# S5 batches of a decoder step on eight cores: partner state by a permutation matmul, Toeplitz in four strips, and u units, tables and modulation moved earlier

## The chip, the cores and the metric

The kernel runs on all 8 cores of one Trainium2 chip (trn2). Every core executes the same program on its own copy of the prompt and on one of eight samples, and writes its share of the rows. The metric is the device time of the slowest core in microseconds, and runs are compared by their median. A core has five engines that work from queues of their own: TensorE (PE, with its weight loads PEld), VectorE (DVE), ScalarE (ACT), GpSimd (POOL) and SyncE (SP), whose queue issues the weight transfers. They meet at semaphores.

## What is computed

Two layers of a decoder: the first mixes by an RWKV7 scan (8 heads) and an S5 state space model (32 groups of 16 channels, 64 complex states), the second by differential attention. The prompt has 1024 rows, a sample 4. The part that matters here is S5:

```python
ar, ai = mag * jnp.cos(li * dt), mag * jnp.sin(li * dt)
...
bu_re = jnp.einsum('btgn,gpn->btgp', uf, bb_re)
bu_im = jnp.einsum('btgn,gpn->btgp', uf, bb_im)
...
A_re, A_im, H_re, H_im = lax.associative_scan(_complex_affine_combine, (a_re, a_im, bu_re, bu_im), axis=1)
hr = H_re + A_re * h0r - A_im * h0i
hi = H_im + A_re * h0i + A_im * h0r
y = (jnp.einsum('btgp,gnp->btgn', hr, W['s5_c_re']) - jnp.einsum('btgp,gnp->btgn', hi, W['s5_c_im']) + W['s5_d'] * uf)
y = jax.nn.gelu(y).reshape(B_, T, D_B)
out = y * jax.nn.sigmoid(y @ W['s5_w_glu'] + W['s5_b_glu'])
```

u is `h @ w_in_ab` in its last 512 columns. Each layer also has modulation vectors `mod = silu(c) @ w_ada + b_ada`.

## The kernel before

Activations lie feature-major on 128 partitions, 1028 columns (1024 prompt rows and 4 sample rows). Weights stream through a ring of four slots of 1 MB (`weight_stream`, `slot_of`, `weights` on SP): an item can be loaded only when PE has used the item that lay in its slot before (`last_in_slot`, the step "weights_used"), and SP issues items strictly in order.

Each engine's program is written out by hand, in order. The RWKV part is a table of slots (`slots()`): each slot runs scan stages, a preparation, a "post" step and the fill-in matmuls of a plan. The last half's post steps (mean, center, square, var, spread, log, exp, norm, gate, out) stand alone at the end, one after the other, on PE, DVE and ACT; after them "rwkv_done" is signalled. Then PE runs:

- 14 transposes of the shift rows, which ACT copies out (`shout`), and two POOL transfers;
- 18 u units: for each of two 256-column weight blocks, 8 units of 128 rows (every eighth row) and one of the sample rows, each 8 matmuls over k. ACT copies each to `U`. Between them PE turns small tables (`s5_turned`, `crow_turned`) and DVE builds the S5 tables from lambda, dt and B (powers, rotation angles);
- five modulation strips (`ada`, items 40 to 44 of 48): `strip_sums` puts 8 products into four 32-row strips, ACT copies the row, `strip_turn` turns it to columns;
- 128 one-column matmuls for the sample's inputs (`us_turned`);
- four batches q of 8 groups (`tensor_s5`, `vector_s5`): `turn_inputs` transposes U; `toeplitz` makes the 128x128 response of a chunk of 8 rows by 16 channels (8 products per group); `turn_x` and `turn_y` transpose the input matrices ABx and ABy; `left` multiplies both with the inputs into banks 0 to 3 (bx) and 4 to 7 (by); DVE rotates them by tables COS and SIN into G1 and G2, scans both over 128 chunks, rotates back into `Hs`, and signals "h_states"; `outputs` adds the Toeplitz part and the state part; ACT applies gelu and PE turns the result into `yT`;
- three more strips (45 to 47) beside the scans of the last batch;
- GLU: four output tiles of 24 matmuls (`ptile`), ACT's sigmoid, DVE's product;
- w_out as high and low parts (`split_item`): ACT casts a weight block to `w_hi` and DVE makes `w_lo` (`split_weights`).

G2 is what G1 becomes when real and imaginary halves change places with a sign: states lie as 64 real over 64 imaginary partitions. In ACT's program the cast of the first w_out block stands ahead of the GLU sigmoids, and that order is left as it is by the change:

```python
for k in range(4):
    split_y(k)
split_weights(AT_OUT[0])
for ft in range(4):
    n, s = next_set()
    ac.wait_ge(*when("set_done", n))
```

Of the kernel before, what the change touches and what calls it, by code (L numbers as in the profile page):

```python
# [25 lines left out]
ALU = mybir.AluOpType  # L26
# [138 lines left out]
def weight_stream(w):  # L165
# [24 lines left out]
    items += dense(w_in, 0, 1792, 2) + [ada[n] for n in ADA_S5] + [[(w["s5_w_glu"], 0, 512)]]  # L190
# [25 lines left out]
    "s5": "shift_turned shout_ready u_done u_copied s5_turned crow_turned crow_copied ut_turned ut_copied toeplitz by_used etx_turned rotated tm_made us_turned us_saved ut_zero "  # L216
# [88 lines left out]
U_UNITS = 2 * U_HALF  # L305

# [96 lines left out]
class Memory:  # L403


    def __init__(self, nc, ctx):
# [73 lines left out]
        self.Z = r.take(2, 3, T)  # L480
        self.lora, self.sgd = r.take(T), r.take(T)
# [47 lines left out]
        r = Region(self.xbuf, KT * T)  # L529
        self.U = r.take(N_G, L8, G_CH)  # L530
        self.yT = r.take(4, T)
# [6 lines left out]
        self.FC, self.FS = r.take(N_G, 8), r.take(N_G, 8)  # L538
        r.at = 6144
        self.BX, self.BY, self.CX, self.CY = (r.take(N_G, G_CH) for _ in range(4))  # L540
        self.h0 = r.take(2, NB, N_G)
        self.h4, self.hfin = r.take(NB, N_G), r.take(N_G)
        self.c = {name: r.take(N_G) for name in S5_ROWS}
        self.s5rows = r.take(4, P)
        self.rows2 = r.take(4, P)
        self.Hs = r.take(8, NC8 + 1)
        r.at = BIG + 3 * T
        self.sT = r.take(T)
        self.BBp = r.take(8, 15, G_CH)
        self.shout = self.BBp.rearrange("p a b c -> p (a b c)")[0:ND, 0:ZT * P]  # L550
        self.COS, self.carry = r.take(8, P), r.take(8, P)
        self.SIN = self.sT[:, 0:1024].rearrange("p (g c) -> p g c", g=8)
        r = Region(self.hbuf, KT * T)
        self.UT = [r.take(8, UW), work[:, 8 * P:8 * P + 8 * UW].rearrange("p (g c) -> p g c", g=8)]
        self.CAp, self.ABx, self.ABy = r.take(8, 16, G_CH), r.take(8, L8, G_CH), r.take(8, L8, G_CH)
        self.q1, self.us = r.take(8, G_CH), r.take(2, N_G)
# [4 lines left out]
        self.ETy, self.G1, self.G2, self.q3 = (r.take(8, P) for _ in range(4))  # L561
# [129 lines left out]
def gpsimd_program(nc, block, led, m, a, o):  # L691
# [3 lines left out]
    def _(pool):  # L695
# [50 lines left out]
        dma(m.SOUT[:, 1, :].rearrange("p (h k) -> p h k", k=C64), a["state_wkv"][0].rearrange("h v k -> v h k"), ("s0_in",))  # L746
        pool.wait_ge(*when("few_out_copied"))
# [4 lines left out]
        for h in range(2):  # L752
            dma(m.s5rows[0:32, 0, 64 * h:64 * h + 64], a["s5_lam_re"], ("s5_in",))
            dma(m.s5rows[0:32, 1, 64 * h:64 * h + 64], a["s5_lam_im"], ("s5_in",))
# [3 lines left out]
        dma(m.c["LOGDT"], a["s5_log_dt"].rearrange("(o g) -> o g", o=1).to_broadcast([P, N_G]), ("s5_in",))  # L758
        dma(m.s5rows[0:32, 2, 0:16], a["s5_d"], ("s5_in",))
# [23 lines left out]
        pool.wait_ge(*when("u_copied", U_UNITS - 1))  # L783
# [41 lines left out]
def tensor_program(nc, block, led, m):  # L825
# [4 lines left out]
    def _(pe):  # L830
# [208 lines left out]
        free_banks()  # L1039
        for s, old, new, prep, post, step in slots():  # L1040
# [6 lines left out]
            fill(PLAN.get(s, ()))  # L1047
        pe.wait_ge(*when("few_out_copied"))
# [5 lines left out]
        for k in range(ZT):  # L1054
            last = tr(banks[0:ND, k // 4, (k % 4) * P:(k % 4) * P + P], m.lastz[:, k, :])
        last.then_inc(*sig("pe", ("shift_turned",)))


        pe.wait_ge(*when("shout_ready"))
        for half in range(2):  # L1060
            n = AT_U + half
            pe.wait_ge(*when("weights_in", n))
            for q in range(U_HALF):
                i = half * U_HALF + q
                if i >= 4:
                    pe.wait_ge(*when("u_copied", i - 4))
                if q < 8:
                    out, cols = banks[:, i % 4, 0:256], slice(q, TP, L8)
                else:
                    out, cols = banks[0:NS, i % 4, 0:256], slice(TP, T)  # L1070
                for k in range(KT):
                    last = mm(out, m.hT[:, k, cols], m.wblock(n)[:, k, :], k == 0, k == KT - 1)
                last.then_inc(*sig("pe", ("u_done", i), *([("weights_used", n)] if q == U_HALF - 1 else [])))
                if i == 5:
                    pe.wait_ge(*when("s5_in"))
                    pe.wait_ge(*when("d_rows"))
                    for r in range(3):
                        last = tr(banks[:, 6, r * 32:r * 32 + 32], m.s5rows[0:32, r, :])
                    last.then_inc(*sig("pe", ("s5_turned",)))
                if 8 <= i < 18:  # L1080
                    k = i - 8
                    pe.wait_ge(*when("crow_in", k))
                    if k >= 2:
                        pe.wait_ge(*when("crow_copied", k - 2))
                    n_rows = P if k < 8 else N_G
                    tr(banks[:, 4 + k % 2, 0:n_rows], m.rows2[0:n_rows, k % 4, :]).then_inc(*sig("pe", ("crow_turned", k)))

        tensor_s5(pe, led, m, mm, tr, ada)
# [3 lines left out]
        pe.wait_ge(*when("mod_biased", N_ADA - 1))  # L1092
        tr(banks[0:N_G, 7, 0:P], m.h4[:, 0, :])
        tr(banks[0:N_G, 7, P:2 * P], m.hfin).then_inc(*sig("pe", ("s5_states_turned",)))
# [393 lines left out]
def tensor_s5(pe, led, m, mm, tr, ada):  # L1488
# [9 lines left out]
    def turn_inputs(q):  # L1498

        if q:  # L1500
            pe.wait_ge(*when("rotated", q - 1))
# [4 lines left out]
    def toeplitz(q):  # L1506


        if q:
            pe.wait_ge(*when("by_used", q - 1))  # L1510
# [10 lines left out]
    def turn_matrix(q, step, src):  # L1521

        for gg in range(8):
            last = tr(banks[:, 6 + gg // 4, (gg % 4) * P:(gg % 4) * P + P], src[:, gg, :, :].rearrange("p j n -> p (j n)"))
        last.then_inc(*sig("pe", (step, q)))

    def turn_x(q):
        pe.wait_ge(*when("input_powers", q))
        turn_matrix(q, "etx_turned", m.ABx)

    def turn_y(q):

        pe.wait_ge(*when("etx_copied", q))
# [1651 lines left out]
```

## Time and profile before

| | |
|---|---|
| median of 3 runs | 2572.53 us (2571.22 to 2641.77) |
| the profiled execution, its own time | 2570.54 us |
| its span, slowest core | 2568.8 us (cores 2548.2 to 2568.8) |
| PE busy | 2243.1 us (87%) |
| DVE busy | 1210.7 us (47%) |
| ACT busy | 714.7 us (28%) |
| chain that ended last | PE 74%, DVE 14%, ACT 6%, DMA 2% |

The span is the time from the first to the last instruction of a core; the run's time is a little longer. Times in the trace are microseconds from the span's start. An engine is busy while it executes; register and semaphore instructions are not counted. PEclk is the share of full clock that PE was granted in a stretch, 0.5 or 1.0 at any moment (1.2 or 2.4 GHz), so that values between are means. A matmul on float32 shows as two records. Line 832 is the helper of all matmuls, 836 of all transposes, 1699 of DVE's two-operand operations, 1705 of its three-operand ones, 2589 and 2592 are ACT's activation and copy.

### The profile page before, as it was taken

To read this page: it belongs to the slowest core of one execution; us is meant where nothing else is said; L and a number is where in the kernel's file an instruction comes from. 1 tells how busy PE (TensorE), PEld (TensorE's weight loads), DVE (VectorE), ACT (ScalarE), POOL (GpSimd) and SP (SyncE) were. 2 spreads that over 40 slices of the span, in tenths; PEclk is the share of its full clock that TensorE was granted. 3 is DMA by queue.
4 is the path that set the end of the run, shared out by engine and by line. 5 is a ranking of instruction groups with operands and counts; after the bars stand their busy time and mean duration, and the time that the engine had idled before them with its cause. 6 is when DMAs were issued, how large, how long until landed. Compare 5 with 4: busy or idle time off the path is not lost.

```text
span 2568.8 us, 45458 instructions; the slowest of 8 cores (2548.2 to 2568.8 us)
## 1 busy us (share of the span) xinstructions
PE 2243.1 (87%) x19549; PEld 1929.2 (75%) x19549; DVE 1210.7 (47%) x2263; ACT 714.7 (28%) x1282; POOL 71.2 (3%) x128
## 2 busy tenths in 40 slices
PE   4889998888888888689799999999999799867696
PEld 2555665656666786569799999999999798745696
DVE  3225554556652678733445445455455710162311
ACT  3433442434432212131521121111212611141101
POOL 1000000000002100000000000000000000003000
PEclk8798898989887978889899999999999899988798
DMA  7310210303332300111111101111111011215694
GB/s 236 104 33 18 74 36 18 108 18 117 100 102 49 88 33 1 33 67 66 33 50 36 64 33 50 50 34 66 33 50 50 17 34 33 90 51 197 194 278 135
DMA packets 150284, 185.08 MB, mean 72 GB/s; under 512 B 4426, under 2 KB 138961, under 8 KB 149828
## 3 DMA queue, kind: packets, MB, share of 16 engines
q1 hardware_dynamic: 142568, 161.54, 20.1%
q0 software_dynamic: 6624, 19.99, 2.4%
q8 instruction: 155, 2.54, 0.4%
q10 hardware_dynamic: 892, 0.65, 0.1%
q14 instruction: 45, 0.37, 0.1%
HBM read 176.01 MB, written 6.14 MB: 71 GB/s over the span
## 4 chain that ended last, share of the span: by engine, by line
PE 74%; DVE 14%; ACT 6%; issue 3%; DMA 2%; ACTq 0%; POOL 0%; SPq 0%; DVEq 0%; another core or an unknown queue 0%; POOLq 0%
PE banks L832 71%; PE banks L836 3%; DVE x_buffer L1705 3%; DVE work L1699 2%; DVE mix_buffer L1699 2%; DVE w_lo L1699 1%; DMA weight_ring<-in_w_ada 1%; ACT work L2589 1%; DVE h_buffer L1699 1%; ACT L2589 1%; ACT x_buffer L2589 1%; DVE work L1705 1%; ACT work L2592 1%; ACT h_buffer L2589 1%; DMA weight_ring<-in_diff_w_qkv 1%
## 5 line engine op out<-in xcount | busy, mean ns | idle before, releaser
L1705 DVE SCALAR_TENSOR_TENSOR x_buffer<-banks,modT,x_buffer 128x684 f32<-128x684 f32 (+2 forms) x408 | 234.5, 575 | 135.9 <-PE banks L832 124.2
L832 PE MATMUL banks<-h_hi,w_hi 128*128 128x342 f32 (+1 forms) x1152 | 246.7, 323 | 22.4 <-DVE h_lo L1699 19.6
L832 PE MATMUL banks<-h_lo,w_hi 128*128 128x342 f32 (+1 forms) x1152 | 246.0, 322 | 0.0
L832 PE MATMUL banks<-h_hi,w_lo 128*128 128x342 f32 (+1 forms) x1152 | 245.9, 322 | 0.0
L832 PE MATMUL banks<-h_buffer,weight_ring 128*128 128x342 f32 (+1 forms) x672 | 233.2, 482 | 13.6 <-ACT h_buffer L2589 7.4
L832 PE MATMUL banks<-work 64*64 64x64 f32 (+7 forms) x3152 | 209.1, 262 | 31.8 <-ACT x_buffer L2589 7.6
L1699 DVE TENSOR_TENSOR work<-work 128x64 f32<-128x64 f32 (+6 forms) x183 | 102.3, 559 | 269.3 <-ACT work L2589 264.1
L832 PEld LDWEIGHTS banks<-h_hi,w_hi 128*128 128x128 f32 x1152 | 195.4, 190 | 25.7 <-issue 25.7
L832 PEld LDWEIGHTS banks<-work 64*64 64x64 f32 (+6 forms) x3152 | 144.6, 144 | 86.4 <-issue 31.9
L832 PEld LDWEIGHTS banks<-h_hi,w_lo 128*128 128x128 f32 x1152 | 195.7, 190 | 0.0
L832 PEld LDWEIGHTS banks<-h_lo,w_hi 128*128 128x128 f32 x1152 | 195.4, 190 | 0.0
L832 PEld LDWEIGHTS banks<-h_buffer,weight_ring 128*128 128x128 f32 x672 | 124.0, 197 | 78.5 <-issue 28.5
L832 PE MATMUL banks<-hidden_hi,w_hi 128*128 128x342 f32 (+1 forms) x768 | 164.5, 322 | 6.9 <-DVE x_buffer L1705 6.9
L832 PE MATMUL banks<-hidden_lo,w_hi 128*128 128x342 f32 (+1 forms) x768 | 163.6, 321 | 0.0
L832 PE MATMUL banks<-hidden_hi,w_lo 128*128 128x342 f32 (+1 forms) x768 | 162.8, 320 | 0.0
L2592 ACT CAST w_hi<-weight_ring 128x2048 fp32r<-128x2048 f32 x44 | 84.0, 1908 | 277.9 <-PE banks L832 267.7
L2589 ACT ACTIVATE work<-banks 128x684 f32<-128x684 f32 (+5 forms) x118 | 59.6, 505 | 361.6 <-PE banks L832 358.5
L1699 DVE TENSOR_TENSOR w_lo<-weight_ring,w_hi 128x2048 fp32r<-128x2048 f32 x44 | 100.9, 2293 | 117.3 <-ACT w_hi L2592 116.7
L2592 ACT COPY work<-banks 128x128 f32<-128x128 f32 (+8 forms) x222 | 75.8, 341 | 265.0 <-PE banks L832 159.8
L832 PEld LDWEIGHTS banks<-hidden_hi,w_hi 128*128 128x128 f32 x768 | 128.2, 189 | 11.5 <-DVE x_buffer L1705 11.3
L832 PEld LDWEIGHTS banks<-hidden_hi,w_lo 128*128 128x128 f32 x768 | 130.4, 189 | 0.0
L832 PEld LDWEIGHTS banks<-hidden_lo,w_hi 128*128 128x128 f32 x768 | 129.5, 188 | 0.0
(290 smaller groups left out, 3432.0 us busy)
## 6 DMA issues: line engine op xcount, KB each, us to landing
weight_ring<-in_w_ada SPq DMA_DIRECT2D x48, 1024.0 KB, 6.2
weight_ring<-in_w_up SPq DMA_DIRECT2D x32, 1024.0 KB, 6.0
weight_ring<-in_w_down SPq DMA_DIRECT2D x32, 1024.0 KB, 5.1
weight_ring<-in_diff_w_qkv SPq DMA_DIRECT2D x12, 1024.0 KB, 5.0
weight_ring<-in_w_out SPq DMA_DIRECT2D x8, 1024.0 KB, 8.8
weight_ring<-in_w_in_ab SPq DMA_DIRECT2D x12, 512.0 KB, 6.4
x_spill<-x_buffer SPq DMA_DIRECT2D x1, 4112.0 KB, 22.0
x_buffer<-x_spill SPq DMA_DIRECT2D x1, 4112.0 KB, 14.6
```

The source lines that it names most:

```text
L832: return nc.tensor.matmul(out, lhsT, rhs, start=start, stop=stop)
L836: return nc.tensor.transpose(out, in_, m.ident[0:k, 0:k])
L1699: do(v.tensor_tensor(out, x, y, op), *steps)
L1705: do(v.scalar_tensor_tensor(out=out, in0=x, scalar=s, in1=y, op0=o1, op1=o2), *steps)
L2589: do(nc.scalar.activation(out, x, f, bias=bias, scale=scale, **kw), *steps)
L2592: do(nc.scalar.copy(out, x), *steps)
```

## The change

- **Order of weights.** The ring now holds u block 0, strips 40 and 41, u block 1, strips 42 to 47, GLU.
- **u units.** Units 0, 1 and 2 follow the last half's mean, var and gate sums on PE; ACT copies two of them inside its post steps. In each block the sample unit comes first. The other 15 units run as before, and between them now lie the shift turns (after unit 4), the ten row turns (units 6 to 15), strips 40 to 44 (after units 5, 7, 12, 14, 16, turned one unit later) and the 128 one-column matmuls (after unit 15).
- **POOL.** Loads of lambda, log_dt and d move ahead (d now broadcast by the transfer); after rwkv_done only B is loaded, and a signed permutation `perm` is made.
- **DVE.** Tables follow the tail at once; powers of batch 0 and rotation tables of batches 0 to 2 are made ahead of the batches, those of batch 3 in batch 0. ABy is not made.
- **Toeplitz.** Each product is 32 columns of weights into one of four row strips; even and odd rows accumulate.
- **Partner.** `turn_y` multiplies ABx by `perm`; G2 and its scan go, and `pair_up` multiplies the scanned G1 by `perm` on PE into banks 6 and 7, in two halves, behind toeplitz(q+1); DVE reads the result there.
- **Strips 45 to 47** follow GLU tiles 1, 2 and 3 (counted from 0), sums and turn together.
- Buffers move accordingly.

```diff
-AT_U = AT_IN + 1 + 2 * N_PAIR + ADA_S5[0] - ADA_FIRST
-AT_ADA_S5 = AT_U + 2
-AT_GLU = AT_ADA_S5 + len(ADA_S5)
+AT_U0 = AT_IN + 1 + 2 * N_PAIR + ADA_S5[0] - ADA_FIRST
+AT_U = (AT_U0, AT_U0 + 3)
+AT_ADA_S5 = [AT_U0 + 1, AT_U0 + 2] + [AT_U0 + 4 + i for i in range(len(ADA_S5) - 2)]
+AT_GLU = AT_ADA_S5[-1] + 1
...
+U_ORDER = [(half, q) for half in range(2) for q in (L8, *range(L8))]
+U_IN_POST = {"mean": 0, "var": 1, "gate": 2}
+U_COPY_IN_POST = {"var": 0, "exp": 1}
+U_SHIFT, U_CROW, U_ADA, U_US = 4, 6, (5, 7, 12, 14, 16), 15
...
+            if post and post[0] == N_HALF - 1 and post[1] in U_IN_POST:
+                u_unit(U_IN_POST[post[1]])
...
+        for i in range(len(U_IN_POST), U_UNITS):
+            u_unit(i)
+            if i == U_SHIFT:
+                pe.wait_ge(*when("rwkv_done"))
+                pe.wait_ge(*when("states_copied"))
+                pe.wait_ge(*when("angles"))
+                for k in range(ZT):
+                    last = tr(banks[0:ND, 4 + k // 4, (k % 4) * P:(k % 4) * P + P], m.lastz[:, k, :])
...
+            if i - 1 in U_ADA:
+                n = ADA_S5[U_ADA.index(i - 1)]
+                strip_turn(n, 6 + n % 2)
+            if i in U_ADA:
+                n = ADA_S5[U_ADA.index(i)]
+                pe.wait_ge(*when("weights_in", at_ada(n)))
...
+                strip_sums(n, 6 + n % 2)
...
             ptile(lambda k: w[:, k, ft * P:ft * P + P], lambda k: m.yT[:, k, :], kts=4,
                   used=AT_GLU if ft == 3 else None)
+            if ft:
+                n = ADA_S5[ADA_S5_FIRST + ft - 1]
+                pe.wait_ge(*when("weights_in", at_ada(n)))
+                pe.wait_ge(*(when("mod_biased", n - 1) if ft > 1 else when("sfin_rows", 1)))
+                strip_sums(n, 7)
+                strip_turn(n, 7)
...
-            for j in range(L8):
-                last = mm(banks[:, 4 + gg // 4, (gg % 4) * P:(gg % 4) * P + P],
-                          m.BBp[:, gg, 7 - j:15 - j, :].rearrange("p j n -> p (j n)"),
-                          m.CAp[:, gg, 7 - j:15 - j, :].rearrange("p j n -> p (j n)"), j == 0, j == L8 - 1)
+            for odd in range(2):
+                for pair in range(4):
+                    j, rows = 2 * pair + odd, slice(32 * pair, 32 * pair + 32)
+                    last = mm(banks[rows, 4 + gg // 4, (gg % 4) * P:(gg % 4) * P + P],
+                              m.BBp[:, gg, 1 - odd:3 - odd, :].rearrange("p j n -> p (j n)"),
+                              m.CAp[:, gg, 7 - j:15 - j, :].rearrange("p j n -> p (j n)"), not odd, bool(odd))
...
+    def pair_up(q):
+        for half in range(2):
+            pe.wait_ge(*when("scanned", q, half))
+            for gg in range(4 * half, 4 * half + 4):
+                last = mm(banks[:, 6 + half, (gg % 4) * P:(gg % 4) * P + P], m.perm, m.G1[:, gg, :])
+            last.then_inc(*sig("pe", ("paired", q, half)))
...
-        tt(m.q3, by[:, :, 0:P], SIN, M)
-        tt(m.G2, by[:, :, 0:P], COS, M, ("by_used", q))
+        tt(m.q3, by[:, :, 0:P], SIN, M, ("by_used", q))
         tt(m.G1, bx[:, :, 0:P], COS, M)
         tt(m.G1, m.G1, m.q3, A)
-        tt(m.q3, bx[:, :, 0:P], SIN, M)
-        tt(m.G2, m.G2, m.q3, S)
...
+        for half in range(2):
+            ve.wait_ge(*when("paired", q, half))
+        partner = banks[:, 6:8, :].rearrange("p b (g c) -> p (b g) c", g=4)
+        tt(m.q3, partner, SIN, M)
```

On ACT, strips 45 to 47 are handled inside the GLU loop:

```diff
                 act(m.sT[:, t0:t1], banks[:, s + c, 0:t1 - t0], ACT.Sigmoid, *([("glu_sig", ft), ("set_free", n)] if c == 2 else []),
                     bias=vec("s5_b_glu", ft))
+            if ft:
+                n = ADA_S5[ADA_S5_FIRST + ft - 1]
+                mod_row(n, False, 7)
+                mod_bias(n, 7)
             ac.wait_ge(*when("glu_used", ft))
```

## Rows read from the trace of the kernel before

**Rows 1.** Chain of waits, 900 to 1143: start, length, what

```profile
900.52 6.99 PE banks L832 x128
...
909.41 15.39 PE banks L832 x128
...
959.98 9.44 PE banks L832 x64
...
1067.51 5.51 PE banks L832 x32
...
1092.84 12.28 PE banks L832 x64
...
1111.41 30.37 PE banks L832 x96
```

**Rows 2.** Busy time by stage: length, PE, PEld, DVE, ACT, POOL, clock, DMA, GB/s

```profile
792.00:807.28 15.28, 9.02 (x24) 3.65 (x24) 3.62 (x6) 7.12 (x10) 2.05 (x3) 0.61 0.01 1
807.28:881.28 74.00, 73.67 (x302) 66.75 (x302) 29.75 (x123) 13.77 (x43) 17.93 (x31) 0.96 0.15 32
881.28:900.52 19.24, 10.86 (x101) 6.46 (x101) 17.42 (x33) 4.83 (x17) 1.99 (x4) 0.67 0.86 248
852.00:888.00 36.00, 33.02 (x180) 28.35 (x179) 31.02 (x123) 9.24 (x32) 6.16 (x12) 1.00 0.14 32
907.44:940.27 32.83, 26.04 (x186) 25.37 (x184) 21.88 (x34) 4.61 (x12) 0.00 (x0) 0.81 0.01 1
940.27:984.92 44.65, 36.73 (x260) 32.36 (x260) 40.63 (x59) 9.84 (x18) 0.00 (x0) 0.86 0.00 1
984.92:1030.40 45.48, 34.76 (x260) 30.74 (x260) 40.62 (x58) 8.54 (x17) 0.00 (x0) 0.92 0.00 1
...
1073.12:1111.41 38.29, 20.75 (x138) 13.02 (x139) 19.72 (x36) 7.14 (x17) 0.00 (x0) 0.71 0.17 55
1111.41:1143.82 32.41, 30.36 (x96) 19.48 (x97) 14.73 (x12) 17.39 (x23) 1.97 (x4) 0.92 0.10 34
```

**Rows 3.** Instructions in time, ACT: the copy of the first u unit

```profile
813.76 0.37 ACT L2592 COPY x_buffer<-banks 128x256 f32<-128x256 f32 x1 [6.53 <-PE banks L832]
```

**Rows 4.** Instructions in time, PE: strips of the sample attention, and a modulation strip

```profile
2318.07 1.08 PE L832 MATMUL banks<-work 128*32 128x128 f32 x16
...
2322.69 0.64 PE L832 MATMUL banks<-work 128*32 128x128 f32 x16
2323.26 1.09 PE L836 MATMUL banks<-ident,weight_ring 128*128 128x128 f32 x8
...
884.97 1.07 PE L832 MATMUL banks<-weight_ring,condT 128*32 128x256 f32 x16 [1.22 <-ACT modT L2589]
885.97 0.61 PE L832 MATMUL banks<-strip_pick,modulation_rows 128*128 128x2 f32 x4
```

**Rows 5.** Instructions in time, DVE: rotation, scans, Toeplitz reads

```profile
940.27 3.74 DVE L1699 TENSOR_TENSOR mix_buffer<-banks,work 128x1024 f32<-128x1024 f32 x3
...
1015.03 3.03 DVE L1705 SCALAR_TENSOR_TENSOR h_buffer<-ident,work,banks 128x128 f32<-128x128 f32 x8 [2.90 <-PE banks L832]
...
1081.50 7.30 DVE L2486 TENSOR_TENSOR_SCAN mix_buffer<-work,mix_buffer 128x128 f32<-128x128 f32 x16
```

**Rows 6.** Instructions in time, ACT: first and last between outputs and left

```profile
1014.99 0.60 ACT L2589 ACTIVATE work<-banks 128x512 f32<-128x512 f32 x1 [14.26 <-PE banks L832]
...
1021.05 1.20 ACT L2592 COPY mix_buffer<-banks 128x512 f32<-128x512 f32 x2
```

**Rows 7.** SP's issues of w_out, one's landing, ACT's cast and sigmoid

```profile
1077.65 43.14 SPq L669 DMA_DIRECT2D weight_ring<-in_w_out  x3
...
weight_ring<-in_w_out SPq DMA_DIRECT2D x1, 1024.0 KB, 4.7
...
1116.10 1.90 ACT L2592 CAST w_hi<-weight_ring 128x2048 fp32r<-128x2048 f32 x1
...
1122.39 1.71 ACT L2589 ACTIVATE work<-banks,vecT 128x342 f32<-128x342 f32 x3
```

More of the change, by code:

```diff
@@ L560, in __init__ @@
         r = Region(self.mbuf[:, 4 * T:8 * T], 4 * T)
-        self.ETy, self.G1, self.G2, self.q3 = (r.take(8, P) for _ in range(4))
+        self.ETy, self.G1, self.q3 = (r.take(8, P) for _ in range(3))
+        self.ABx = r.take(8, L8, G_CH)
         self.kT = self.mT
@@ L1039, in _, with u_unit @@
         free_banks()
+        def u_unit(i):
+            half, q = U_ORDER[i]
+            n = AT_U[half]
+            if i % U_HALF == 0:
+                pe.wait_ge(*when("weights_in", n))
+            if i >= 4:
+                pe.wait_ge(*when("u_copied", i - 4))
+            if q < 8:
+                out, cols = banks[:, i % 4, 0:256], slice(q, TP, L8)
+            else:
+                out, cols = banks[0:NS, i % 4, 0:256], slice(TP, T)
+            for k in range(KT):
+                last = mm(out, m.hT[:, k, cols], m.wblock(n)[:, k, :], k == 0, k == KT - 1)
+            last.then_inc(*sig("pe", ("u_done", i), *([("weights_used", n)] if i % U_HALF == U_HALF - 1 else [])))
         for s, old, new, prep, post, step in slots():
@@ L1047, in _ @@
             fill(PLAN.get(s, ()))
+            if post and post[0] == N_HALF - 1 and post[1] in U_IN_POST:
+                u_unit(U_IN_POST[post[1]])
+        pe.wait_ge(*when("s5_rows_in"))
+        pe.wait_ge(*when("mod_biased", ada_batch(N_PAIR - 1)[-1]))
+        for r in range(3):
+            last = tr(banks[:, 6, r * 32:r * 32 + 32], m.s5rows[0:32, r, :])
+        last.then_inc(*sig("pe", ("s5_turned",)))
         pe.wait_ge(*when("few_out_copied"))
@@ L1051, in _ @@
         last.then_inc(*sig("pe", ("states_turned",)))
[L1054 to L1086, printed above, removed]
@@ L1573, in turn_outputs @@
         last.then_inc(*sig("pe", ("y_turned", q)))
-    pe.wait_ge(*when("u_copied", U_UNITS - 1))
-    ada(ADA_S5[:ADA_S5_FIRST])
-    pe.wait_ge(*when("mod_biased", ADA_S5[ADA_S5_FIRST - 1]))
-    pe.wait_ge(*when("us_in"))
-    for g in range(N_G):
-        us = m.UsA[:, g, :, :].rearrange("p j n -> p (j n)")
-        mm(banks[0:64, 7, g:g + 1], us, m.ident[0:NB, 0:NB])
-        last = mm(banks[64:128, 7, N_G + g:N_G + g + 1], us, m.ident[0:NB, 0:NB])
-    last.then_inc(*sig("pe", ("us_turned",)))
+    toeplitz(0)
     turn_inputs(0)
-    pe.wait_ge(*when("us_saved"))
-    toeplitz(0)
     turn_x(0)
@@ L1597, in tensor_s5 @@
             pe.wait_ge(*when("by_used", q))
-            ada(ADA_S5[ADA_S5_FIRST:])
+        pair_up(q)
         outputs(q)
@@ L2295, in vector_s5 @@
         m.c[name] for name in S5_ROWS[1:])
-    ve.wait_ge(*when("s5_in"))
-    rows = m.s5rows
-    for jj in range(1, L8):
-        cp(rows[0:32, 2, jj * 16:jj * 16 + 16], rows[0:32, 2, 0:16], *([("d_rows",)] if jj == 7 else []))
-    ts(m.BY[64:128, :, :], m.BY[64:128, :, :], -1.0, M)
     ve.wait_ge(*when("s5_turned"))
@@ L2337, in vector_s5 @@
     tt(FI, FI, W2, M)
+    ve.wait_ge(*when("s5_in"))
+    ts(m.BY[64:128, :, :], m.BY[64:128, :, :], -1.0, M)
     fr, fi = rep(FR, G_CH), rep(FI, G_CH)
@@ L2424, in rotations @@
         ec, es = over(m.EC[:, gs, 0:16], 8), over(m.ES[:, gs, 0:16], 8)
-        c, s, t = wide(COS), wide(SIN), wide(m.q3)
+        c, s, t = *(wide(x) for x in m.turns[q]), wide(m.q3)
         tt(c, fc, ec, M)
@@ L2440, in output_powers @@
         cp(m.CAp[:, :, 7, :], m.CX[:, gs, :])
-        cp(m.BBp[:, :, 7, :], m.BX[:, gs, :], ("powers", q))
-    rotations(0)
+        cp(m.BBp[:, :, 1, :], m.BX[:, gs, :], ("powers", q))
+    do(v.memset(m.CAp[:, :, 0:7, :], 0.0))
+    ve.wait_ge(*when("crow_copied", 1))
+    output_powers(0)
+    input_powers(0)
+    for q in range(3):
+        rotations(q)
     ve.wait_ge(*when("u_copied", U_UNITS - 1))
-    ve.wait_ge(*when("crow_copied", 9))
-    do(v.memset(m.CAp[:, :, 0:7, :], 0.0))
-    output_powers(0)
     ve.wait_ge(*when("us_saved"))
@@ L2491, in vector_s5 @@
         if q < 3:
-            rotations(q + 1)
+            ve.wait_ge(*when("ety_turned", q))
+            input_powers(q + 1)
+        if q == 0:
+            rotations(3)
 def vector_sample_attention(nc, led, m, V_):
@@ L2766, in _, with u_copy @@
         ac.wait_ge(*when("vecs_made"))
+        c = m.c
+        def u_copy(i):
+            half, q = U_ORDER[i]
+            gs = slice(16 * half, 16 * half + 16)
+            ac.wait_ge(*when("u_done", i))
+            if q < 8:
+                cp(m.U[:, gs, q, :], banks[:, i % 4, 0:256].rearrange("p (g n) -> p g n", n=G_CH), ("u_copied", i))
+            else:
+                if i == 0:
+                    ac.wait_ge(*when("few_out_copied"))
+                cp(m.Us4[:, 256 * half:256 * half + 256], banks[0:NS, i % 4, 0:256], ("u_copied", i))
         late = ()
@@ L2801, in crow @@
             act(dst[64:128], src[64:128], ACT.Copy, ("crow_copied", k), scale=sign)
[L2803 to L2816 removed]
+        for i in range(len(U_COPY_IN_POST), U_UNITS):
+            u_copy(i)
+            if i == len(U_COPY_IN_POST):
                 ac.wait_ge(*when("angles"))
```

170 lines of the change are left out of this document (98 added, 72 removed).

## Prediction

> **What bounds the kernel now.** I read the page first: TensorE (PE) is busy 87% of the span and carries 74% of the chain that ended last, so an average says that PE bounds. The diff touches only the S5 mixer of layer 0 and the ends of the stages around it, so I went to the stages. The busy time by stage [rows 2] shows that between 881 and 1111 us nothing is at its limit: the stretch with the five modulation strips has PE busy 10.9 of 19.2 us, and the first batch cycle (940.27 to 984.92) has VectorE (DVE) busy 40.6 of 44.65 us. The chain of waits [rows 1] then gives the order: 128 one-column matmuls (6.99 us), the Toeplitz products (15.39), the output products (9.44), the input products called left (5.51). Batch q goes left, DVE rotation and scan, outputs on PE, then DVE work for the next batch. That loop runs three times from 940.27 to 1073.12, 44.3 us each, and DVE is its long part. Behind it comes GLU, where PE works 30.37 us without a break [rows 1] and is the bound.
>
> The sum is made against the profiled execution, span 2568.8 and time 2570.5 us, 2 us under the median of 2572.5. I add the 2 at the end.
>
> **Part 1: u units under the RWKV tail, modulation and tables under the u units.** The tail from 792 to 807.28 has PE busy 9.0 of 15.3 us at 0.61 of its clock [rows 2]. Three u units go into it. The first u unit of before, started after a pause, took 813.76 - 807.28 = 6.5 us [rows 3]; the other 17 took (881.28 - 813.76) / 17 = 3.97 each, turns between them included. PE order becomes mean, u, var, u, gate, u: 792 + 6.9 (tail work without the 14 shift turns, about 2.1) + 6.5 + 2 x 3.97 + 0.4 (S5 row turns) - 2 (var and gate sums, no longer at half clock) = 811.7. Var is behind the first unit, so the tail's DVE and ACT steps and rwkv_done come some 4 us late; who waits for that are POOL's loads of B and the shift turns, and neither is needed before about 819. Moving the loads of lambda, log_dt and d ahead on POOL's queue lets the angle chain start right behind the tail. On POOL's queue the permutation (a memset and two selects) now stands behind the loads of B and ahead of the shift rows; its user, the second turn, comes some 75 us later.
> Then 15 units at 3.97 (59.6), shift turns 2.0, five strips at 1.07 + 0.61 [rows 4] (8.4), the 6.99 matmuls, and 0.6 for a copy: 811.7 + 77.6 = 889.3. Before, this point was 907.5 [rows 1]. **-18.2.** The ring order puts strips 40 and 41 between the two u blocks, the next three are loaded when the first block ends, some five units ahead of use, so I charge no DMA wait; the old stretch had the DMA at 0.86 [rows 2]. The tables cost DVE about 36 us (852 to 888, 31 busy [rows 2]), now from about 816, and then about 26 operations of 1.25 on powers and rotations: done about 884, under the u units by 5 us. If they were late, only Tm and two memsets would wait. Bounds of this part: -12 to -22.
>
> **Part 2: entry into the batches.** Before: 907.44 to 940.27, 32.8 us [rows 2]. Toeplitz in four 32-column strips is not in this stage, but the same shape (128 rows, 32 columns, 128 moving) is in the sample attention: 16 records in 0.64 us at full clock, 1.08 at half, and what follows starts 0.57 after [rows 4]. Eight groups: 4.6 us, at half clock 8, for 15.39. Then input turns 1.0, their copies 2.1, ETx copy 1.2, the second turn as 16 ordinary records 1.9 (15.39 / 128 each; it was a transpose of 1.0), ETy copy 1.2, left 5.5, signals 0.4: 17.9. **-14.9**; at half clock throughout 25.
> The Trainium skill, TensorEngine Tiling (Array Packing), Key Properties, says that a change of tiling mode drains TensorE, and the new code changes it three times a batch. The alternation in the sample attention shows no such gap: the transposes start at 2323.26, before the strips' modelled end at 2323.33 [rows 4]. By the rule a fraction of a microsecond per change would be added; by the row nothing is, and I add nothing.
>
> **Part 3: the batch cycle.** DVE loses the partner's rotation, half the scans and, in the loop, most of the rotation tables; the sum on its path is 3 x 1.25 (rotation, a third of 3.74 each), 0.8 (eight-column steps), 3.65 (half of the scans' 7.30 [rows 5]), 1.25, then the partner product and subtraction 2 x 1.25, 0.2: 12.2. New in it is a wait for pair_up on PE, whose queue has toeplitz(q+1) and the input turns ahead: 1.3 + 4.6 + 1.0 + gap 0.6 + 2 x 0.95 = 9.4 after left, just where DVE gets there (9.5). At half clock it is 15. I take 1.0 (bounds 0 and 5.5). Outputs: 9.44, and 12.28 when PE had paused [rows 1]; a pause of 3 us is now there, so 10.9. From outputs to the next left on ACT: 1014.99 to 1022.25 = 7.3 [rows 6], and 0.5 for the dearer second turn. Left 5.5. Sum 37.4. Tm (3.03 [rows 5]), carry and output powers take 8 us on DVE beside that ACT chain, and so no longer count; the 11 us of powers and rotation left after batch 0 lie under its outputs. Three cycles and one table load: 113.5 for 132.9. **-19.4**; bounds 100 and 155.
>
> **Part 4: end of the batches.** 38.3 us before [rows 2]; now 12.7 + 12.28 + 6.3 (1105.1 to 1111.41 [rows 1]) = 31.3. **-7.0.**
>
> **Part 5: three strips inside GLU.** Strips 45 to 47 went beside the last scans for nothing; now they follow GLU tiles 1, 2 and 3 (from 0). Strip 45 lies in ring slot 0, which the first w_out block needs. That block was issued at 1077.65, 34 us ahead of GLU [rows 7]; SP now holds it until PE has done tiles 0 and 1 and the strip. And ACT casts that block (w_hi) ahead of its first sigmoid, so ACT waits for the load, and PE, at strip 45's turn, for ACT's second sigmoid and row copy. From GLU's start: tile 0 9.6 (sigmoid at 1122.39 behind a table load), tile 1 6.9 ((30.37 - 9.6) / 3), strip 1.07, issue 0.4, landing 4.7, cast 1.9, table load 1.3, sigmoid 1.71 [rows 7], product 1.25, split 1.05, sigmoid 1.7, copy 0.4, turn 1.0: 33.0. PE has then stood 15 us, so tile 2 is taken at 9.6: 42.6; sigmoid, copy and turn 2.8; tile 3 6.9; again 2.8: 55.1. Before, 32.4 [rows 2]. **+22.7.** Without the held load, 6.3 (three times 2.8, less 2.1 that was waited behind the last tile anyway).
>
> Sum: -18.2 - 14.9 - 19.4 - 7.0 + 22.7 = -36.8, so 2533.7 for the profiled execution and **2536** for the median. The later layers are not touched.
>
> **Rivals.** (A) The held w_out load costs less, down to 6.3: 2520. Against it: nothing in the diff moves the cast behind the sigmoids. (B) PE keeps 2.4 GHz through the batches: outputs 9.4, left 3.9, no pair wait, cycle 33; 17 us off: 2519. For it, the longest stretch that PE has to stand in a cycle is now about 3 us (the scans behind pair_up, the copies before left); against it, the clock of these stages was 0.81 to 0.92 even with twice the Toeplitz work [rows 2]. (C) The other side: with PE's work shrunk, it stays at 1.2 GHz. Toeplitz 8, turns 2, pair 3.7, so DVE gets its partner at 15 and the states at 17.7; outputs 17, ACT chain 9.5, left 7: 51 a cycle, 41 more in three, 13 more at entry and end: 2590, slower than before by 17. It decides from a cycle of about 47 us. The last stage of before, clock 0.71 at PE busy 20.7 of 38.3 [rows 2], speaks for it; the outputs there, which came back to full speed on their own, against. (D) Strips don't overlap and Toeplitz still costs 15: about 10 a batch, 2576; [rows 4] speak against it.
>
> **How the numbers follow.** Forecast 0.58 (own range 2520 to 2552), A 0.10, B 0.17, C 0.08, D 0.02, something not listed 0.05. 2% of 2572.5 is 51 us, about what a measurement here can tell from no change. A and B land at 2519 and 2520, just over it, so a bit more than half of their 0.27 counts as faster, with 0.06 of the forecast's own edge: faster 0.22. Slower by over 2% needs 2624, more than C: 0.04. The range 2508 to 2562 holds the forecast, A, B and partly cold batches, and leaves out C.
>
> **What would show it.** Right: first input turns near 889; Toeplitz under 6 us; batch cycles near 37 with ACT's copies, not DVE, ahead of left; in GLU a PE gap of about 15 us ended by ACT, with w_out's issue behind tile 1. Wrong: GLU still 32 to 39 us, cycles over 45 with the clock at 0.5 to 0.6, or DVE idle long for pair_up.

## Result and the profile after

The changed kernel takes 0.9865 of the time before, interval 0.9848 to 0.9882: about 35 us off 2573. The interval lies clear below 1, but the gain is less than the 2% that counts as a difference here. The profiled execution took 2535.27 us (span 2533.5, slowest core 3) where the one before took 2570.54 (span 2568.8, slowest core 6); two more took 2539.07 and 2543.98. The raw median, 2580.75, holds three runs in which the cores of one die ran at a lower clock; such runs (two of four of e1, three of seven of e10, four of seven of e8) are left out of every ratio and comparison.

The two slowest cores start their last scan tile at different times (its mean sum begins at 792.10 before, 788.32 after), so stages are compared by their lengths. The chain of waits of core 3 after the change, against [rows 1]:

```profile
865.34 21.51 PE banks L857 x308
...
894.72 3.86 PE banks L857 x32
...
911.00 10.96 PE banks L857 x64
...
949.23 12.21 PE banks L857 x64
...
986.77 12.21 PE banks L857 x64
...
1024.66 12.09 PE banks L857 x64
...
1043.02 17.43 PE banks L857 x64
1060.47 4.77 DMA weight_ring<-in_w_out
1065.37 1.87 issue
1067.24 1.28 ACT L2634
...
1074.90 11.04 PE banks L857 x28
...
1088.18 7.65 PE banks L857 x28
```

The row of 15.39 us of Toeplitz products of [rows 1] is gone; as strips they take 3.70 us at the end of the first row (Part 2 below has their own row). Left takes 3.86 or 5.51, the outputs 10.96 to 12.21. New is the middle of GLU: a load of w_out lands on the path, and ACT's work follows it. Busy time by stage, same columns and same events as [rows 2] from 907.44 on (entry, three batch cycles, end of the batches, GLU to the first split product):

```profile
883.16:898.67 15.51, 11.49 (x193) 10.67 (x192) 7.87 (x19) 4.96 (x13) 0.00 (x0) 1.00 0.87 273
898.67:936.90 38.23, 29.18 (x284) 23.27 (x284) 30.06 (x43) 9.86 (x18) 0.00 (x0) 0.87 0.00 1
936.90:974.45 37.55, 29.30 (x284) 23.02 (x284) 22.71 (x38) 8.55 (x17) 0.00 (x0) 0.86 0.00 1
974.45:1011.42 36.97, 28.93 (x284) 22.55 (x284) 18.58 (x32) 8.54 (x17) 0.00 (x0) 0.86 0.00 1
1011.42:1043.02 31.60, 17.64 (x94) 12.53 (x95) 12.65 (x25) 4.43 (x8) 0.00 (x0) 0.70 0.00 1
1043.02:1098.54 55.52, 38.53 (x157) 23.84 (x157) 15.41 (x12) 19.58 (x30) 1.96 (x4) 0.80 0.17 58
```

DVE was busy 40.6 of 45 us in the first two cycles before; now it is 30.1, 22.7 and 18.6 of 37 to 38. In the second and third cycle PE is the busiest engine, and on this core its granted clock is no higher, 0.86 to 0.87. Where GLU stands still, on PE, then on SP and ACT (instructions in time):

```profile
1059.34 1.07 PE L857 MATMUL banks<-weight_ring,condT 128*32 128x256 f32 x16
1074.90 1.02 PE L857 MATMUL banks<-strip_pick,modulation_rows 128*128 128x2 f32 x4 [14.49 <-ACT modulation_rows L2637]
...
1060.47 0.37 SPq L686 DMA_DIRECT2D weight_ring<-in_w_out  x1
...
1065.33 1.90 ACT L2637 CAST w_hi<-weight_ring 128x2048 fp32r<-128x2048 f32 x1 [17.62 <-DMA weight_ring<-in_w_out]
```

Strip 45 ends, SP issues the block at once, it lands 4.77 later, ACT casts it after 17.62 idle, and PE waits 14.49 in all for a row copy that stands behind that cast.

Stage by stage, what the time changed by (us):

| stage | predicted | measured (slowest core of each) | medians over the eight cores |
|---|---|---|---|
| mean sum to the entry | -18.2 | 115.3 to 94.8: -20.5 | 112.4 to 93.4: -19.0 |
| entry | -14.9 | 32.8 to 15.5: -17.3 | 32.9 to 18.1: -14.8 |
| three cycles | -19.4 | 132.85 to 112.75: -20.1 | 132.8 to 107.6: -25.2 |
| end of the batches | -7.0 | 38.3 to 31.6: -6.7 | 38.2 to 30.7: -7.5 |
| GLU to the first split product | +22.7 | 32.4 to 55.5: +23.1 | 32.4 to 54.5: +22.1 |
| sum | -36.8 | -41.5 | -44.4 |

Core 3, the slowest after the change, is the odd one out: the other seven cores agree within 0.2 us in every stage. Their entry took 18.1 and their three cycles 107.6, the second at a granted clock of 1.00 in 33.1 us; core 3 alone has no such cycle.

The two mean sums lie 3.8 apart, so the first split product comes 45.3 earlier. From there to the end core 3 needs 1435.0 where core 6 before needed 1425.0, in code that the change touches only in one wait of DVE: 45.3 - 10.0 = 35.3 = 2570.54 - 2535.27.

### The profile page after: what moved, and what is told of

Read it like the earlier page. It is cut to its first block, busy times and chain, and to the rows that moved or that the text cites. A ratio compares the mean times of both kernels' runs of the same rounds, so it can differ in the third digit from the quotient of the medians.

```text
span 2533.5 us, 45601 instructions; the slowest of 8 cores (2506.7 to 2533.5 us)
## 1 busy us (share of the span) xinstructions
PE 2206.4 (87%) x19645; PEld 1889.4 (75%) x19645; DVE 1166.7 (46%) x2196; ACT 714.8 (28%) x1282; POOL 71.6 (3%) x131
## 4 chain that ended last, share of the span: by engine, by line
PE 73%; DVE 12%; ACT 6%; DMA 4%; issue 3%; ACTq 1%; POOL 0%; DVEq 0%; SPq 0%; POOLq 0%
PE banks L857 70%; PE banks L861 3%; DVE x_buffer L1758 3%; DVE work L1752 2%; DVE mix_buffer L1752 2%; DVE w_lo L1752 1%; ACT work L2634 1%; DMA weight_ring<-in_w_up 1%; ACT L2634 1%; DVE work L1758 1%; DMA weight_ring<-in_diff_w_qkv 1%; ACT x_buffer L2634 1%; ACT h_buffer L2634 1%; DMA weight_ring<-in_w_ada 1%; ACT work L2637 1%
## 5 line engine op out<-in xcount | busy, mean ns | idle before, releaser
L857 PE MATMUL banks<-work 64*64 64x64 f32 (+5 forms) x3536 | 195.7, 261 | 35.2 <-ACT x_buffer L2634 7.6
L857 PEld LDWEIGHTS banks<-h_hi,w_hi 128*128 128x128 f32 x1152 | 195.6, 190 | 23.1 <-issue 23.1
L857 PEld LDWEIGHTS banks<-work 64*64 64x64 f32 (+4 forms) x3536 | 141.0, 138 | 86.9 <-issue 32.4
```

Source lines behind the costliest of these rows:

```text
L857: return nc.tensor.matmul(out, lhsT, rhs, start=start, stop=stop)
```

## Experiments

Landmarks of each profile, medians over its eight cores, in us (to about 0.1), read from PE's instructions in time: the start of the last tile's mean sum, the first Toeplitz product (before: the first input turns), GLU's first product, the first split product, and the core's end. The last column is the profiled run.

| kernel | mean to entry | entry to GLU | GLU to split | mean to split | split to end (mean) | run |
|---|---|---|---|---|---|---|
| before | 112.4 | 203.7 | 32.4 | 348.5 | 1424.2 | 2570.54 |
| changed | 93.4 | 156.4 | 54.5 | 304.2 | 1428.5 | 2535.27 |
| e1 strips beside the last scans | 94.0 | 156.4 | 31.5 | 281.2 | 1430.3 | 2524.26 |
| e2 cast later | 94.8 | 157.6 | 39.2 | 292.9 | 1436.0 | 2530.25 |
| e3 Toeplitz four times | 94.1 | 202.9 | 55.4 | 351.6 | 1425.9 | 2589.61 |
| e4 u units behind the tail | 96.8 | 156.4 | 54.5 | 307.6 | 1429.8 | 2538.19 |
| e9 early strips behind u | 101.8 | 158.5 | 54.5 | 314.4 | 1425.3 | 2544.43 |
| e12 both, and shift turns first | 111.5 | 158.8 | 54.8 | 324.6 | 1428.5 | 2554.23 |
| e5 partner on DVE once more | 94.9 | 187.0 | 55.8 | 337.7 | 1426.6 | 2555.49 |
| e7 idle products ahead of outputs | 93.4 | 151.5 | 55.5 | 300.4 | 1431.0 | 2549.51 |
| e8 e1 and idle products | 94.8 | 146.6 | 32.2 | 273.6 | 1425.7 | 2500.19 |

In most profiles these stretches agree within 2 us on most cores (e2 and e9 spread wider), while whole runs of one kernel differ by 10 or more, so the stretches are what the experiments are read by.

**e1: the strips back beside the last batch's scans**, on two banks that are free there.

```diff
-                strip_sums(n, 7)
-                strip_turn(n, 7)
...
             pe.wait_ge(*when("by_used", q))
+            first, mid, end = ADA_S5[ADA_S5_FIRST:]
...
+            strip_sums(first, 4 + first % 2)
...
+            strip_sums(mid, 4 + mid % 2)
+            strip_turn(first, 4 + first % 2)
...
+            strip_sums(end, 4 + end % 2)
+            strip_turn(mid, 4 + mid % 2)
         pair_up(q)
+        if q == 3:
+            strip_turn(end, 4 + end % 2)
```

The three are strips 45, 46 and 47; the two lines taken out stood in GLU, and ACT's part moves along, ahead of the last batch's gelu.

> Nothing is left out. The three late modulation strips (45 to 47) stand beside the last batch's scans again, as before the change, but on banks 4 and 5, which are free once DVE has read the by half, so that the partner products keep banks 6 and 7. Theory (part 5 of the prediction): the stretch from GLU's first product to the first split product is 55.5 us because strip 45 holds the ring slot of w_out's first block, and the strips themselves add about 6; both go, so the stretch is 32 to 33 us, the last batch and its end (68.6 us from its by half to GLU) stay within 2 us, and the run comes to about 2513 to 2516, ratio to the kernel before about 0.977 to 0.979. Rival 1: the strips are not covered in the last batch, where ACT's three rows and bias adds stand ahead of the gelu: 68.6 becomes 73 or more and half of a quarter of the gain is lost, run about 2518 to 2520. Rival 2: the GLU stretch is long for a reason of its own (sigmoid, gating): it stays at 50 or more and the run stays near 2536.

GLU took 31.5 on six of eight cores, 38.2 on the two whose granted clock was lower (cores 4 and 5: 0.917 and 0.921 over the run). On the six the end of the batches did not grow (core 0: 30.69 from the by half to GLU, as on the changed kernel's core 0); on the two it took 34.1. PE on core 0, in the last batch:

```profile
1009.59 1.93 PE L857 MATMUL banks<-weight_ring,condT 128*32 128x256 f32 x32 [1.39 <-DVE mix_buffer L1761]
...
1013.28 1.07 PE L857 MATMUL banks<-weight_ring,condT 128*32 128x256 f32 x16 [1.22 <-ACT modT L2643]
...
1014.76 3.75 PE L857 MATMUL banks<-mix_buffer,msk 128*128 128x128 f32 x16
```

The strips fit between the by half and the scans. Theory right, both rivals out: -23.0 from mean to split. The runs took 2508.32 and 2524.26, on either side of the 2513 to 2516 expected. **e10** is the same kernel once more:

> The same kernel as e1, for an interval, since two of its four runs were disturbed. Theory: ratio to before 0.976 to 0.980, and between 0.988 and 0.993 of the changed kernel's. Rival: what GLU gains is lost behind it, as some cores of e1 fell to a lower clock there: ratio 0.983 or more.

Ratio 0.9798 [0.9764, 0.9831], 0.993 of the changed kernel's (0.9798 / 0.9865), both at the weak end of what was expected; the interval reaches past 0.98, so a gain of 2% is not shown. The stretch is again 281.2.

**e2: only the cast of w_out's first block moved**, on ACT and on DVE.

```diff
-        split_weights(AT_OUT[0])
         for ft in range(4):
...
             split_y(4 + ft)
+            if ft == 2:
+                split_weights(AT_OUT[0])
```

> Nothing is left out. The strips stay inside GLU; only the cast of w_out's first block (ACT's half and DVE's half of it) moves from ahead of the first sigmoid to behind the third tile's split. Theory: the late load is harmful only because ACT waits for it with all sigmoids queued behind; moved, the stretch from GLU's first product to the first split product falls from 55.5 to 38 to 40 us (the strips' own 6 to 7 over the 32.4 of before) and the run to about 2519 to 2522. Rival: the strips' own handovers between PE and ACT are what costs (PE waits for ACT's row, ACT for PE's turn, three times): the stretch stays over 50 and the run at about 2535.

GLU 39.2 (38.6 to 41.1 on six cores, 47.7 on the two whose granted clock was 0.73 there). On core 1 PE's three waits for ACT's row copies are all about 1.2 long, and the cast waits for nothing:

```profile
1047.08 0.61 PE L857 MATMUL banks<-strip_pick,modulation_rows 128*128 128x2 f32 x4 [1.26 <-ACT modulation_rows L2638]
...
1067.44 0.69 PE L857 MATMUL banks<-strip_pick,modulation_rows 128*128 128x2 f32 x4 [1.07 <-ACT modulation_rows L2638]
...
1059.35 1.90 ACT L2638 CAST w_hi<-weight_ring 128x2048 fp32r<-128x2048 f32 x1
```

So 15.3 of the 22.1 that GLU grew by (54.5 - 32.4) come from the place of the cast, ahead of the sigmoids in ACT's queue, and the strips themselves cost 6.8. The run (2530, where 2519 to 2522 was expected) was longer than the stage says; the column split to end has the difference, and its cause was not found.

**e3: each Toeplitz product made four times**, which brings its PE time back to about that of the full-width form.

```diff
-            for odd in range(2):
+            for odd in (0, 1) * 4:
```

> The same sums are made four times over, each pass starting anew, so each batch's Toeplitz product takes about 14.8 us of PE instead of 3.7, near what the full-width form of before took (15.4). Theory (parts 2 and 3): the strips' shorter time is on the path at the entry and in each batch, since DVE now reaches the partner product about 4 us after PE has finished: the entry grows by 11 (15.5 to 26 or 27), each of three cycles by 8 to 11 (from 37.6), in all 35 to 44, run about 2570 to 2580, which is the time before the change. Rival: PE's slack in a batch hides it, as it waits for DVE there anyway: the entry alone grows, cycles by 3 at most, in all under 20, run under 2556.

From the entry to GLU 202.9, 46.5 more; before it was 203.7. Chain of waits on core 1, entry and first cycle:

```profile
887.68 3.70 PE banks L857 x128
891.38 2.51 issue
...
915.34 1.24 DVE mix_buffer L1752
916.62 7.19 PE banks L857 x256
923.81 1.02 PE banks L861 x8
924.84 9.12 PE banks L857 x272
934.08 1.24 DVE mix_buffer L1752
```

PE now sits on the chain from the by half to the partner product, where the changed kernel has DVE's scans. On core 1 the entry (881.83 to 915.34) took 33.5 for the 18.1 of most cores of the changed kernel, 4.2 of it PE waiting for nothing that the profile shows (1.06, 2.51 and 0.59 of issue); its three cycles took 136.4 for 107.6. With PE's Toeplitz work about as long as before, what DVE was relieved of brings next to nothing: 1 us, or 5 if the 4.2 are taken off. The run, 2589.61, was longer than the 2570 to 2580 expected: on cores 2 and 3 the stretch took 366 to 372.

**e5: DVE makes the partner state once more** into a free buffer, beside TensorE's.

```diff
-        tt(m.q3, by[:, :, 0:P], SIN, M, ("by_used", q))
+        tt(m.q3, by[:, :, 0:P], SIN, M)
+        tt(m.Hs[:, :, 1:129], by[:, :, 0:P], COS, M, ("by_used", q))
...
+        tt(m.q3, bx[:, :, 0:P], SIN, M)
+        tt(m.Hs[:, :, 1:129], m.Hs[:, :, 1:129], m.q3, S)
...
+            do(v.tensor_tensor_scan(m.Hs[:, gg, 1:129], mag, m.Hs[:, gg, 1:129], 0.0, M, A))
```

> Nothing is left out; work is added. DVE makes the partner state of before once more, into a buffer that is free then (three multiplies or subtractions of 128 by 1024 and eight scans a batch, 3.7 + 3.6 = 7.4 us), and the by banks are given back behind the second read of them; TensorE's partner product stays. Theory (part 3): DVE's chain from the by half to the states is the path of a batch, so each of the four batches gets 7 to 8 us longer (cycle 37.6 to 45), in all about 29, run about 2560 to 2565. Rival: PE's cold outputs or ACT's copies set the cycle and hide it: 3 us a batch at most, run under 2550.

Entry to GLU 187.0, 30.6 more, 7.6 a batch: all of DVE's added time counts. Of the 47 us from entry to GLU (203.7 - 156.4), the change with DVE's old partner work still there (the strips, and the tables ahead of the batches) would have had 17 (203.7 - 187.0), and DVE's relief without the short strips, by e3, 1 to 5; the other 25 to 29 need both.

**e4: the u units and the exponential back behind the tail.**

```diff
-U_IN_POST = {"mean": 0, "var": 1, "gate": 2}
+U_IN_POST = {}
```

> Nothing is left out. The first three units of the u projection and ACT's exponential of the step size go back behind the closing sums of the scan's last tile. Theory (part 1): those units run in gaps in which PE waits for the tile's norm, so moving them back costs their time: from the tail's mean sum to the first Toeplitz product 104 to 107 us instead of 94.8, the run 9 to 12 longer. Rival: the first product is set by DVE's tables, which wait for other things, or the tail gives the gaps back: 95 to 98 us, the run within 3.

96.8, 3.4 more: the theory's 9 to 12 was wrong, the rival right. So where do the 19 us of this stretch lie (112.4 - 93.4)? **e9** puts the five early strips and the one-column sums behind the whole u projection, with the old weight order:

```diff
-    items += [u[0], *late[:2], u[1], *late[2:], [(w["s5_w_glu"], 0, 512)]]
+    items += [*u, *late, [(w["s5_w_glu"], 0, 512)]]
...
-U_SHIFT, U_CROW, U_ADA, U_US = 4, 6, (5, 7, 12, 14, 16), 15
+U_SHIFT, U_CROW, U_ADA = 4, 6, ()
...
+        ada(ADA_S5[:ADA_S5_FIRST])
```

> Nothing is left out. The five early modulation strips and the one-column sums of u go back behind the whole u projection, in the weight order of before; the u units in the tail, the tables and everything later stay as changed. Putting the u units back behind the tail cost only 3.4 us (and 2 on the undisturbed cores), so the 20 us that the stretch from the mean sum to the first Toeplitz product got shorter must lie elsewhere. Theory: they lie in these strips, with the landing of their weights, and in the sums: the stretch grows by 12 to 18 (from 93.4 to 105 to 111), run about 2548 to 2554. Rival: it lies in the removed waits on the tables and the earlier loads of the small rows, so the strips cost no more behind the units than among them: the stretch grows by 5 at most.

98.1 on the three cores on which no weight came late, 101 to 104 on the others, where the chain has this (core 1):

```profile
864.26 8.90 DMA weight_ring<-in_w_ada
873.21 2.89 PE banks L857 x20
```

That is the DMA of before's stage 881.28 to 900.52 [rows 2]. Without a late weight it is the rival's price, 4.7; with one, 8 to 10.6, still under the theory's 12 to 18. **e12** undoes both, and puts the 14 shift turns ahead of the first unit again, with PE waiting for ACT's copy of them:

```diff
+        for k in range(ZT):
+            last = tr(banks[0:ND, k // 4, (k % 4) * P:(k % 4) * P + P], m.lastz[:, k, :])
+        last.then_inc(*sig("pe", ("shift_turned",)))
+        pe.wait_ge(*when("shout_ready"))
         for i in range(len(U_IN_POST), U_UNITS):
             u_unit(i)
```

> Nothing is left out. Three moves of part 1 are undone together: the u units in the tail (e4, +3.4 alone), the early strips and the one-column sums among the units (e9, +4.7 on cores without a late weight, +10 with one), and the 14 turns of the shift rows, which go back ahead of the first unit, with PE waiting for ACT's copy of them. Theory: the last of these is worth about 5 (before, the first unit began 15.2 after the mean sum, with a wait of 3.7 on ACT; in e4 9.8), and the three add to most of the 20.5 that the stretch got shorter: from the mean sum to the first Toeplitz product 107 to 114 us, against 93.4 to 94.8 changed; the run about 2550 to 2556. Rival: the tables and the early loads of small rows carry the rest: the stretch stays at 104 or less.

111.5, within 1 us of before. Instructions in time on PE, the first units of e4 and of e12, each on core 0:

```profile
792.52 19.54 PE L857 MATMUL banks<-weight_ring,h_buffer 128*4 128x256 f32 x80
```

```profile
802.49 12.74 PE L857 MATMUL banks<-weight_ring,h_buffer 128*4 128x256 f32 x41 [3.18 <-ACT work L2634]
```

They begin 9.8 and 15.0 after their mean sums (782.69 and 787.53); before, 15.2 (807.28 [rows 2] - 792.10). Where the stretch got shorter shows when each group of PE's instructions is charged with the time from its start to the start of the next group, on cores on which no weight came late (sums over PE's instructions in time, us):

| PE, from the mean sum to the first Toeplitz product | before, core 0 | changed, core 0 | e12, core 3 |
|---|---|---|---|
| closing sums of the tail, with the gaps behind them | 8.5 | 3.6 | 8.4 |
| 14 shift turns, with the wait behind them | 5.9 | 1.5 | 5.3 |
| 18 u units | 72.0 | 72.9 | 72.7 |
| five strips, sums and turns | 15.8 | 7.5 | 14.8 |
| 128 one-column sums | 6.9 | 5.6 | 7.5 |
| other turns | 2.8 | 2.2 | 2.7 |
| sum | 111.9 | 93.4 | 111.4 |

So of 18.5 us the strips and the one-column sums have 9.6, the gaps of the tail 4.8 and the shift turns, with ACT's copy that PE had waited for, 4.4. Undone one at a time the moves cost less (3.4 in e4, 4.7 in e9 without a late weight), because PE then loses less at the other groups; undone together they cost 18.1.

**e7: ten idle products of 128 by 128** ahead of the outputs in the first three batches.

```diff
         pair_up(q)
+        if q < 3:
+            pe.wait_ge(*when("ut_copied", q + 1))
+            for i in range(10):
+                mm(banks[:, 3, 0:P], m.perm, m.G1[:, 7, :])
         outputs(q)
```

> Nothing is left out; ten idle products of 128 by 128 (about 3 us) go to PE in batches 0 to 2, between the partner product and the outputs, into a bank that is free there. Theory: the outputs take 11 to 12.3 us in three of four batches instead of the 9.4 of rows of before because PE has stood idle for 2.9 us ahead of them and its granted clock falls; with work in that gap they take about 9.5, a cycle 35.5 instead of 37.6, the three cycles together 5 to 8 less, run about 2529 to 2531. Rival: the outputs are long for another reason (their own operands, or the batch as a whole at a lower clock): no cycle gets shorter by more than 0.7, or the idle products push the outputs back, and the run stays at 2534 to 2540.

Chain of waits on core 0, the outputs of the four batches:

```profile
910.59 9.44 PE banks L857 x64
...
946.06 9.44 PE banks L857 x64
...
979.17 9.44 PE banks L857 x64
...
1013.46 11.96 PE banks L857 x64
```

9.44 three times, 11.96 in the batch without idle products. Entry to GLU 151.5, 4.9 less, just under the 5 to 8 expected; GLU, whose first tile starts at a lower clock (0.77 for 0.85 in its first 10 us on core 0), takes 1.0 back. The run, 2549.51, missed the 2529 to 2531 expected. Two cores are the reason, whose granted clock was 0.911 and 0.912 over the run and whose stretch took 312; on the other six it is 300.4. The clock records of these two hold, beside 0.5 and 1.0, a third level of 0.81, which no core of the kernels before and after the change shows; core 7's second cycle ran at 0.82 and took 36.2. **e8** has e1's strips and the idle products in all four batches:

> Nothing is left out. The strips stand beside the last batch's scans as in e1, and the ten idle products stand ahead of the outputs in all four batches. Theory: the two gains add, since the one is in GLU and the other in the outputs: from the tail's mean sum to the first split product 274 to 277 us (281.2 in e1, 300.4 with the idle products alone, 304.1 in the changed kernel, 348.4 before), that is 4 to 7 off e1; the run at 2503 to 2510 where no core falls to a lower clock, ratio to before about 0.974 to 0.977. Rival: in the last batch PE is already busy with the strips, and what the warm outputs give is lost in GLU, whose first tile came 1 us slower with the idle products: 280 or more, run as e1.

Slowest core (1), the outputs and GLU:

```profile
913.45 9.44 PE banks L857 x64
...
948.90 9.44 PE banks L857 x64
...
982.03 9.44 PE banks L857 x64
...
1016.45 9.44 PE banks L857 x64
...
1032.16 30.09 PE banks L857 x96
```

Mean to split 273.6, 7.6 under e1 and 74.9 under before, at the good end of what was expected; ratio 0.9737 [0.9706, 0.9767], with runs of 2498.49, 2500.19 and 2509.60. This one is faster by over 2% and beats both kernels.

## Why the prediction was right

The forecast was 2533.7 for the profiled execution, which took 2535.27, and 2536 for the median; the middle one of the three runs in the ratio took 2539.07. Stage by stage the mechanism was right. That the total agrees to 2 us is partly luck: the stages brought 41.5 instead of 36.8 on the slowest cores (44.4 in the medians), the slowest mean sum began 3.8 earlier, and core 3 lost 10.0 behind the split. Step by step:

- **Part 1** had the size, -20.5 (-19.0 in the medians) for -18.2, and its split. In the working the strips and the one-column sums go from 26.2 (19.24 + 6.99) to 16.0, the tail, the turns and the units from 89.3 to 81.3: -10.2 and -8.0. The table behind e12 has -9.6 and -8.9. What the heading of the part names first, units under the tail, is worth 3.4 by e4; the working took the wait behind the shift turns out together with the turns, without pricing it. As it says, no DMA wait came: none is on the chain there, and e9 shows what it costs otherwise.
- **Part 2**: Toeplitz was put at 4.6 and took 3.70 for its 128 records; left was put at 5.5 and took 3.86 on core 3. On core 0 the entry was 18.1 with a clock of 0.81 and left at 5.68, and 18.1 on all seven other cores, so the working's 17.9 is right for a core that enters at that clock. The Trainium skill, TensorEngine Tiling (Array Packing), Key Properties, has the engine drained when the tiling mode changes. That would show as a gap between the full-width turns and the strips; the trace has none that can be read, as the working assumed, though a batch has four such changes and not three. PE on core 3, the entry's strips, then turns, strips, partner product in the first batch:

```profile
883.16 3.70 PE L857 MATMUL banks<-work 128*32 128x128 f32 x128
...
902.88 1.09 PE L861 MATMUL banks<-ident,x_buffer 128*128 128x128 f32 x8 [0.97 <-DVE h_buffer L1752]
903.90 1.96 PE L857 MATMUL banks<-work 128*32 128x128 f32 x64
905.78 2.34 PE L857 MATMUL banks<-mix_buffer,msk 128*128 128x128 f32 x16
```

  In the first batch each starts before the modelled end of the one ahead. Start to start the 64 strip records take 1.88, for half of 3.70, so nothing over 0.1 us shows for a change.
- **Part 3** came to 112.75 for 113.5 on core 3, by terms that were off both ways; on the other seven cores it was 6 too high (107.6), as they had one cycle at full clock. On core 3, DVE's path: 898.67 to 910.94 is 12.3, for 12.2. Pair wait: none in three batches, about 0.9 in the last, for 1.0. Outputs 10.96, 12.21, 12.21, for 10.9. Left 3.86, 5.51, 3.86 for 5.5. ACT's chain 11.0 (with a table load), 7.4 and 8.5, for 7.8.
- **Part 4** -6.7 for -7.0, by the same terms.
- **Part 5** was right in each step: held block, issue behind strip 45, landing 4.77 for 4.7, PE's wait 14.49 for 15, tile 2 at 32.8 for 33.0 after GLU's start. e2 settles its two halves, 15.3 for the held load and 6.8 for the strips, where the text had 16.4 and 6.3.
- **The rivals.** A fell: 23.1. What it would have given is what e2 built. B fell on core 3, whose cycles have a clock of 0.86 to 0.87, and with it for the run. On the other seven cores it came true in one cycle of three, and its price of 33 was right. Core 0 of the changed kernel, its second cycle:

```profile
923.79:956.91 33.12, 24.88 (x284) 19.89 (x284) 22.72 (x38) 8.54 (x17) 0.00 (x0) 1.00 0.00 1
```

  With idle products (e7, core 0) two of three cycles take 33.1 and 33.4. C and D fell with the 3.70 us of Toeplitz and cycles of 37.
- **"The later layers are not touched"** holds for the code but for one wait of DVE, not for the time. From the split to PE's row of 640 products in layer 1 (1996.69 on core 3, 2041.65 on core 6 before) every core of both kernels takes 897.5 to 898.2. Behind it core 3 lost 10: it waited 3.2 longer for its third weight block for the projections than core 6 did before (8.57, the row here, for 5.40), the 96 products behind that took 13.30 for 11.07, a load of cached rows was waited for 8.40 instead of 6.44, and the remaining 2.6 are spread. From core 3's chain:

```profile
2174.54 8.57 DMA weight_ring<-in_diff_w_qkv
```

  Nothing shows it as a price of the change: e8, the fastest kernel, needs 1425.7 from the split to the end in the mean, e3, as slow as before, 1425.9, and e2 1436.0. What makes one execution lose this and another not was not found. It does set the run, which is the slowest core's: the mean over cores fell by 37.2 (2557.9 to 2520.7), while from the fastest to the slowest core it went from 20.6 to 26.8.

## To carry to other kernels

A block moved out of one wait takes its buffers along: before moving work that reads from a ring, look up which later load gets that slot and which in-order queue reads that load first. Here that cost 22 to 23 us, about what any single stage gained, and putting the work back where PE waited anyway, on two banks that had just come free, removed it, on six of eight cores at no cost (e1). Where two engines are both close to the path, relieve both, and price each by adding its old work back (e3, e5): the two gains are far from additive.

## What the runs showed of the hardware

- Four strips of 32 columns run side by side without a loss that shows: 64 products in float32 (128 records, 128 rows, 128 moving columns) take 3.70 us with 32 columns of weights in four strips, at a granted clock of 1.00, and took 15.39 with 128 columns [rows 1], at 0.93: 4.2 times less.
- After 2.88 us without PE work a batch's outputs took 10.9 to 12.3 in most batches, at a granted clock of 0.73 to 0.84, their first products 0.6 to 0.8 each where later ones take 0.4 to 0.5; ten idle products in that gap brought all 64 records to 9.44 at 1.00 (e7, six cores). The pause alone doesn't decide it: on the changed kernel's core 0 the same 2.88 stood ahead of outputs of 12.17 (at 897.92) and of 9.43 (at 936.12). What else does was not tried.
- PE waited 4.2 us for nothing that the profile shows when 512 short records stood in a row (e3's entry, core 1), and not in the later batches, where 256 run in 7.19.
